# Hybrid decoder layer with product-key experts on eight cores: ScalarE exponents, sample key and value from token tiles, paired scratch rows, later cache copies

### Which function is being tuned?

```python
xn = rms_norm(x); q, k, v, u, gv = split(xn @ w_in)        # q, k normed and rotated
# sample tokens: attention over the 128 cached keys and the new one;
# the oldest cached key is outside the window
k_all = concat([cache_k, k]); v_all = concat([cache_v, v])
attn = softmax([q . k_all / 8, sink]) @ v_all
new_k_sample, new_v_sample = k_all[:, -128:], v_all[:, -128:]
h = x + concat([rms_norm(attn), rms_norm(u * mixed(gv))]) @ w_out
# experts: 16384 of one neuron each, 8 heads, top 16
g = softmax(best16)                                       # best16: the 16 best summed scores
y = h + sum_k g_k * gelu(expert_u[e_k] . xn2) * expert_v[e_k]
```

### Which lines change?

1. `Ge = e ** Gd` on GpSimd becomes `Ge = Exp(Gd)` on ScalarE: in items 7, 10, 13 and 15 of the first stage, then at step 26 of each window that routes a block.
2. The sample's new key and value are no longer stored and read back into row 0 of `KSj` and `VSj`. VectorE computes the new score from `qs` and `ks`, row 0 of `PTs` is zeroed, and the new term is added to numerator and denominator.
3. `UTs` and `Vs` hold pairs of chunks, 4 KB to a partition, in rows of 2048 + 64 elements; they are loaded as 64 pairs through three buffers each (before: 128 chunks, five buffers each). Score loads in the conveyor go through two buffers instead of four.
4. The copies of the cache into `nk_s` and `nv_s` move from item 6 to windows 5 and 7 of the conveyor.

```diff
 (SyncE)
-                if i == 6:
-                    sp.dma_start(out=nk_s[:, 0:127, :], in_=ck[:, 1:128, :]).then_inc(s["ks_st"], 16)
-                    sp.dma_start(out=nv_s[:, 0:127, :], in_=cv[:, 1:128, :]).then_inc(s["ks_st"], 16)
...
-                    sp.wait_ge(s["qks"], each(SPOS))
-                    sp.dma_start(out=nk_s[:, 127, :], in_=kf[0:NS, :]).then_inc(s["ks_st2"], 16)
-                    sp.dma_start(out=nv_s[:, 127, :], in_=vf[0:NS, :]).then_inc(s["ks_st2"], 16)
-                    sp.wait_ge(s["ks_st2"], 32)
-                    sp.wait_ge(s["kv_all"], 32)
-                    sp.dma_start(out=KSj[0:1, :, :], in_=nk_s[:, 127:128, :].rearrange("b j c -> j b c")).then_inc(s["kv_ld"], 16)
-                    sp.dma_start(out=VSj[0:1, :, :], in_=nv_s[:, 127:128, :].rearrange("b j c -> j b c")).then_inc(s["kv_ld"], 16)
                 if i == SPOS:
+                    sp.wait_ge(s["kvnew"], 1)
+                    sp.dma_start(out=nk_s[:, 127, :], in_=knew[0:NS, :]).then_inc(s["ks_st"], 16)
+                    sp.dma_start(out=nv_s[:, 127, :], in_=vnew[0:NS, :]).then_inc(s["ks_st"], 16)
...
+            def load_u(q):
+                if q < NCH // 2:
+                    sp.wait_ge(s[f"UTs_cast{q // 16}"], 128)
+                if q >= NRP:
+                    sp.wait_ge(s["act_ps"], 2 * (q - NRP) + 2)
+                sp.dma_start(out=UTb[q % NRP][:, :, :].rearrange("p c x -> p (c x)"), in_=UTs[q % (NCH // 2), :, 0:2048]).then_inc(s[f"U_ld{q % NRP}"], 16)
...
             for n in range(LAST_STEP):
-                if n >= NR:
-                    load_u(n)
-                    load_v(n)
+                if n >= 2 * NRP and n % 2 == 0:
+                    load_u(n // 2)
+                if n >= 2 * NRP and n % 2 == 1:
+                    load_v(n // 2)
...
-                if k in (0, 2, 4, 6) and w == 0:
+                if k in (0, 2) and w == 0:
                     load_scores(POS[3], k // 2)
-                if k in (22, 24, 26, 28) and w + 4 < NSUB:
+                if k in (9, 13) and w + 3 < NSUB:
+                    load_scores(POS[w + 3], k // 4)
+                if k in (22, 24) and w + 4 < NSUB:
                     load_scores(POS[w + 4], (k - 22) // 2)
...
+                if k == 17 and w == 5:
+                    sp.dma_start(out=nk_s[:, 0:127, :], in_=ck[:, 1:128, :]).then_inc(s["ks_st"], 16)
+                if k == 17 and w == 7:
+                    sp.dma_start(out=nv_s[:, 0:127, :], in_=cv[:, 1:128, :]).then_inc(s["ks_st"], 16)
 (GpSimd)
-                pool.tensor_tensor(out=Ge[0:n, :], in0=etile[0:n, :], in1=Gd[0:n, :], op=ALU.pow).then_inc(s["Ge"], 1)
...
-                    pool.dma_start(out=UTs[k * 4:(k + 1) * 4], in_=UT_d[k * 4:(k + 1) * 4]).then_inc(s[f"UTs_cast{k // 8}"], 16)
+                    pool.dma_start(out=UTs[k * 2:(k + 1) * 2, :, 0:2048].rearrange("c p x -> p c x"), in_=UT_d[k * 2:(k + 1) * 2].rearrange("c p x -> p c x")).then_inc(s[f"UTs_cast{k // 8}"], 16)
 (ScalarE)
+            def gate_exponents(p):
+                n = sub_rows(ORDER[p])
+                act.wait_ge(s["Gd"], p + 1)
+                act.activation(out=Ge[0:n, :], in_=Gd[0:n, :], func=AF.Exp).then_inc(s["Ge"], 1)
...
+                    if n - first_step(w) == 26 and w + 3 < NSUB:
+                        gate_exponents(POS[w + 3])
 (VectorE, sample item)
-                    v.wait_ge(s["kv_ld"], 32)
+                    v.wait_ge(s["kv_all"], 32)
+                    v.wait_ge(s["qks"], each(i))
+                    v.tensor_tensor(out=pv[0:Pn, :]..., in0=qs..., in1=ks..., op=ALU.mult).then_inc(s["pn"], 1)
+                    v.wait_ge(s["pn"], 1)
+                    v.tensor_reduce(out=pnew[0:Pn, :], in_=pv..., axis=AX.X, op=ALU.add).then_inc(s["pn"], 1)
...
+                    v.wait_ge(s["ss_ex"], 2)
+                    v.memset(PTs[0:1, :], 0.0).then_inc(s["pt0"], 1)
...
+                        v.tensor_tensor(out=dk, in0=dk, in1=pnew[0:Pn, kv * 4:(kv + 1) * 4], op=ALU.add).then_inc(s["md"], 1)
+                        v.tensor_tensor(out=num, in0=Ov[:, :, 0:64], in1=num, op=ALU.add).then_inc(s["md"], 1)
```

More of the change, by code:

```diff
@@ L26 @@
 SMP = NT
-NR, LAG = 5, 2
+NRP, LAG = 3, 2
+ROW = 2048 + 64
 NPAIR = 54
@@ L105, with score_buffer, score_loads, before_in_buffer @@
 LEAD_PARTS = (2, 0, 2, 2)
+EXPONENTS = (7, 10, 13)
 FILL = dict([(i, 1 + i % 2) for i in range(5, NT + 1)] + [(NT + 1, 2)])
+def score_buffer(p, u):
+    return u if p < 4 else u % 2
+def score_loads(p, u):
+    return p + 1 if p < 4 else 4 + 2 * (p - 4) + u // 2 + 1
+def before_in_buffer(p, u):
+    if p < 4:
+        return 4 * (p - 1) + u + 1
+    if u >= 2:
+        return 4 * p + u - 1
+    return 4 * (p - 1) + (u + 1 if p == 4 else u + 3)
 class Sems:
@@ L179, in build_nc @@
     wsT_d = din("wsT", [128, 8, 128])
-    UT_d = din("UT", [NCH, 128, 1024])
-    V_d = din("Vv", [NCH, 128, 1024])
+    UT_d = din("UT", [NCH // 2, 128, 2048])
+    V_d = din("Vv", [NCH // 2, 128, 2048])
     y_p = dout("y_p", [TPC, 1024])
@@ L189, in build_nc @@
     ngv_s = dout("ngv_s", [NS, 512])
-    UTs = nc.dram_tensor("UTs", [NCH, 128, 1024], BF16, kind="Internal").ap()
-    Vs = nc.dram_tensor("Vs", [NCH, 128, 1024], BF16, kind="Internal").ap()
+    UTs = nc.dram_tensor("UTs", [NCH // 2, 128, ROW], BF16, kind="Internal").ap()
+    Vs = nc.dram_tensor("Vs", [NCH // 2, 128, ROW], BF16, kind="Internal").ap()
     XTs = nc.dram_tensor("XTs", [NT + 1, 128, 8, 128], BF16, kind="Internal").ap()
@@ L249, in build_nc @@
         T.update(t)
[L250 to L253, removed]
+        t, o = place(nc, o, [("UTb0", [128, 2, 1024], BF16), ("XTr", [128, 8, 768], BF16), ("UTb2", [128, 2, 1024], BF16), ("Vb1", [128, 2, 1024], BF16)])
         T.update(t)
         assert o <= o_small
+        t, _ = place(nc, o_e + 4096, [("UTb1", [128, 2, 1024], BF16)])
+        T.update(t)
         t, o = place(nc, o_small, [(f"{x}b{i}", [128, 8, 128], BF16) for x in "AB" for i in range(2)] + [
@@ L259, in build_nc @@
         assert o <= o_wt, (o, o_wt)
-        t, o = place(nc, max(o_wt + 131072, o_end - 9716), [("hb", [128, 1024], F32), ("Vb2", [128, 1024], BF16), ("Vb4", [128, 1024], BF16)])
+        t, o = place(nc, max(o_wt + 131072, o_end - 9716), [("hb", [128, 1024], F32), ("Vb2", [128, 2, 1024], BF16)])
         T.update(t)
-        t, o = place(nc, max(o, o_end), [("Vb1", [128, 1024], BF16), ("UTb2", [128, 1024], BF16)])
+        t, _ = place(nc, max(o, o_end), [("knew", [128, 128], F32), ("vnew", [128, 128], F32), ("pnew", [128, 8], F32), ("pv", [128, 512], F32)])
+        T.update(t)
+        t, o = place(nc, max(o, o_end), [("Vb0", [128, 2, 1024], BF16)])
         T.update(t)
@@ L276, in build_nc @@
         wqT = [T[f"wqT{i}"] for i in range(4)]
-        KSj, VSj, KSb, KTs, VSa, PTs, OsT = (T[k] for k in ("KSj", "VSj", "KSb", "KTs", "VSa", "PTs", "OsT"))
+        KSj, VSj, KSb, KTs, VSa, PTs, OsT, knew, vnew, pnew, pv = (T[k] for k in ("KSj", "VSj", "KSb", "KTs", "VSa", "PTs", "OsT", "knew", "vnew", "pnew", "pv"))
         WT, WS, XTr, hb = (T[k] for k in ("WT", "WS", "XTr", "hb"))
-        UTb, Vb, HT = [T[f"UTb{i}"] for i in range(NR)], [T[f"Vb{i}"] for i in range(NR)], [T[f"HT{i}"] for i in range(3)]
+        UTb, Vb, HT = [T[f"UTb{i}"] for i in range(NRP)], [T[f"Vb{i}"] for i in range(NRP)], [T[f"HT{i}"] for i in range(3)]
         Ab, Bb, Sb = [T[f"Ab{i}"] for i in range(2)], [T[f"Bb{i}"] for i in range(2)], [T[f"Sb{i}"] for i in range(4)]
@@ L298, in build_nc @@
         F1b = F1[:, :].bitcast(BF16)
-        s = Sems(nc, top, [f"{x}_cast{q}" for x in ("UTs", "Vs") for q in range(4)] + [f"{x}_ld{i}" for x in ("U", "V") for i in range(NR)] + [f"S_ld{i}" for i in range(4)] + [f"XT_ld{i}" for i in range(4)] + [
+        s = Sems(nc, top, [f"{x}_cast{q}" for x in ("UTs", "Vs") for q in range(4)] + [f"{x}_ld{i}" for x in ("U", "V") for i in range(NRP)] + [f"S_ld{i}" for i in range(4)] + [f"XT_ld{i}" for i in range(4)] + [
             "consts0", "consts", "early", "win0", "win1", "win2", "win3", "wout", "in_ld0", "in_ld1", "in_ld2", "in_ld3", "y_st0", "y_st1",
             "wq0", "wq1", "wq2", "wq3", "skT", "wc_ps", "wc_outA", "wc_outD", "R_ps", "R_out", "S_st", "XT_st",
-            "nkp_st", "ks_st", "ks_st2", "kv_all", "kv_ld", "ngv_st",
+            "nkp_st", "ks_st", "kv_all", "ngv_st", "kvnew", "pn", "pn_ex", "pt0",
             "setup_d", "setup_a", "x_sq", "x_rms", "fd", "xn", "xnT_ps", "xnT", "kv_ps", "q_ps", "u_ps", "gv_ps",
@@ L344, in load_scores @@
             def load_scores(p, u):
-                m = ORDER[p]
+                m, b = ORDER[p], score_buffer(p, u)
                 if p >= 1:
-                    sp.wait_ge(s["S_used"], 4 * (p - 1) + u + 1)
-                sp.dma_start(out=Sb[u][0:sub_rows(m), :], in_=Ss[128 * m:128 * m + sub_rows(m), u * 512:(u + 1) * 512]).then_inc(s[f"S_ld{u}"], 16)
+                    sp.wait_ge(s["S_used"], before_in_buffer(p, u))
```

(94 more changed lines are left out.)

8 lines of the change are left out of this document (1 added, 7 removed).

### Where does the old version spend its time?

The page is one execution under the profiler, slowest core; times in us unless marked ns, Lnnn a source line. Parts: engine busy times, 40 slices in busy tenths (PEclk is TensorE's granted clock), DMA queues, the critical chain, the costliest instruction groups (busy, mean ns, idle before and its releaser), DMA issues.

```text
span 3055.6 us, 51947 instructions; the slowest of 8 cores (3018.3 to 3055.6 us)
## 1 busy us (share of the span) xinstructions
PE 2499.2 (82%) x15144; PEld 1349.3 (44%) x15144; DVE 1645.0 (54%) x4908; ACT 923.9 (30%) x1905; POOL 395.6 (13%) x103
## 2 busy tenths in 40 slices
PE   3626463464546789999999999999999999999998
PEld 1312221222222456555555555555555555555543
DVE  3423563656565777755756656667557554331111
ACT  2413332333333433323323323233223333231111
POOL 1000020303020022202112022022022020000000
PEclk7657676676767799999999999999999999999999
DMA  9899888788862588766766667677667666666778
GB/s 176 124 131 125 147 116 114 139 128 146 126 120 68 169 262 269 210 207 210 215 205 215 207 202 222 205 208 220 198 213 218 207 197 198 207 202 208 223 227 266
DMA packets 288844, 569.40 MB, mean 186 GB/s; under 512 B 60672, under 2 KB 65984, under 8 KB 283920
## 3 DMA queue, kind: packets, MB, share of 16 engines
q1 hardware_dynamic: 279472, 488.49, 52.4%
q0 software_dynamic: 9104, 77.60, 20.9%
HBM read 605.27 MB, written 107.48 MB: 233 GB/s over the span
## 4 chain that ended last, share of the span: by engine, by line
PE 74%; DVE 8%; DMA 6%; issue 5%; ACT 5%; another core or an unknown queue 1%; SPq 1%; DVEq 0%; ACTq 0%; POOL 0%; POOLq 0%
PE p_T L737 28%; PE p_O L763 10%; PE p_M L763 9%; PE p_T L763 4%; PE p_F L763 4%; PE p_F L531 4%; PE p_F L693 4%; PE p_M L680 3%; DMA s_UTb<-UTs 3%; PE p_M L595 2%; PE p_T L595 2%; DMA s_win_b<-win 1%; PE p_T L525 1%; ACT L837 1%
## 5 line engine op out<-in xcount | busy, mean ns | idle before, releaser
L737 PE MATMUL p_T<-s_XTr,s_UTb 128*128 128x384 bf16 (+3 forms) x6144 | 1023.5, 310 | 24.4 <-DMA s_UTb<-UTs 21.2
L964 ACT ACTIVATE s_HT<-p_T 128x384 bf16<-128x384 f32 (+3 forms) x768 | 351.5, 458 | 1425.1 <-PE p_T L737 1425.1
L737 PEld LDWEIGHTS p_T<-s_XTr,s_UTb 128*128 128x128 bf16 x6144 | 581.3, 98 | 455.3 <-issue 51.3
L1345 DVE TENSOR_TENSOR s_HT<-s_HT,s_WT 128x128 bf16<-128x128 bf16 (+2 forms) x1024 | 274.0, 288 | 709.3 <-ACT s_HT L964 708.9
L491 POOL TENSOR_TENSOR s_Ge<-s_iotaf,s_Gd 128x128 f32<-128x128 f32 (+1 forms) x17 | 353.2, 20779 | 1411.9 <-DVE s_Gd L1260 1411.9
L763 PE MATMUL p_O<-s_Vb,s_HT 128*128 128x512 bf16 x1536 | 459.4, 381 | 3.0 <-DVE s_hb L1310 3.0
L763 PE MATMUL p_M<-s_Vb,s_HT 128*128 128x512 bf16 x1280 | 416.9, 379 | 2.5 <-DVE s_hb L1310 2.5
L903 ACT CAST s_WT<-p_F 128x512 bf16<-128x512 f32 x512 | 295.5, 580 | 12.0 <-PE p_F L693 11.7
L763 PE MATMUL p_F<-s_Vb,s_HT 128*128 128x512 bf16 x640 | 242.5, 379 | 2.5 <-DVE s_hb L1310 2.5
L763 PE MATMUL p_T<-s_Vb,s_HT 128*128 128x512 bf16 x640 | 242.6, 379 | 0.0
L525 PE MATMUL p_T<-s_identb,s_xn_b 128*128 128x128 bf16 (+1 forms) x280 | 33.7, 296 | 225.0 <-DVE s_xn_b L986 114.4
(11 more groups left out here) (173 smaller groups left out, 2120.4 us busy)
## 6 DMA issues: line engine op xcount, KB each, us to landing
s_UTb<-UTs SPq DMA_DIRECT2D x768, 256.0 KB, 3.9
s_Vb<-Vs SPq DMA_DIRECT2D x768, 256.0 KB, 3.6
UTs<-UT POOLq DMA_DIRECT2D x32, 1024.0 KB, 29.0
Vs<-Vv POOLq DMA_DIRECT2D x32, 1024.0 KB, 35.8
Ss<-s_Sst SPq DMA_DIRECT2D x16, 1024.0 KB, 5.6
s_Sb<-Ss SPq DMA_DIRECT2D x64, 256.0 KB, 4.6
s_xt<-xp SPq DMA_DIRECT2D x17, 512.0 KB, 6.2
y_p<-s_ht SPq DMA_DIRECT2D x16, 512.0 KB, 6.8
```

The source lines that it names most:

```text
L737: mm = pe.matmul(A[:, c0:c1], lhsT=UTb[n % NR][:, dc * 128:(dc + 1) * 128], rhs=XTr[:, dc, base + c0:base + c1], start=(dc == 0), stop=(dc ...
L964: act.activation(out=HT[n % 3][:, c0:c1], in_=A[:, c0:c1], func=AF.Gelu).then_inc(s["gelu"], 1)
L1345: last = v.tensor_tensor(out=hv, in0=hv, in1=WT[:, s0:s1, n % NCH, :], op=ALU.mult)
```

### How long did it take before?

| | us |
|---|---|
| median of 3 runs | 3215.65 |
| lowest and highest | 3059.41, 3432.5 |
| profiled execution, its own time | 3057.12 |
| its span on the slowest core | 3055.6 |
| spans of the eight cores | 3018.3 to 3055.6 |

### What did the forecast say?

An HBM round trip was taken to bound the kernel around the sample item, TensorE the conveyor. 3057 - 36 - 22 - 8 + 6 + 4 = 3001 us, called 2998 us for less crowded DMA queues; range 2968 to 3040 us.

### What happened to the run time?

Faster: a run takes 0.88% less time than it did.

| | before | after |
|---|---|---|
| median of the runs, us | 3059.41 (5 runs) | 3026.98 (5 runs) |
| profiled span of the slowest core, us | 3055.6 | 3024.2 |
| spans of the eight cores, us | 3018.3 to 3055.6 | 3010.3 to 3024.2 |
| start of the last output projection, slowest core, us | 986.0 | 950.5 |
| first conveyor matmul, mean of the eight cores, us | 1008.6 | 989.4 |

The changed kernel takes 0.9912 of the time before (95% interval 0.9884 to 0.9940). That is about 27 us. Disturbed executions are left out of the ratios, so a median beside a ratio can differ from it. All of the gain is in the first stage: over the eight cores the conveyor starts 19.2 us earlier on average and takes as long as before.

A forecast was written before the change was run, and what follows sets the result against it.

The forecast's parts named there:

- two waits of the first stage: First stage: the sample item's round trip through HBM, 36 us off, and ScalarE's score-store wait behind the cache copies, 22 us off.
- the conveyor's terms: Conveyor: paired loads issued earlier give back 8 us; table loads around Exp add 6 us, the moved cache copies 4 us.
- less crowded DMA queues: First stage: less crowded DMA queues may give a few us more, taking the forecast from 3001 to 2998 us.
- so 36 us come off the path: Sample item: transfers of 19.77 and 17.69 us through HBM go; perhaps 2 us of small operations stay.
- With the copies gone I take off 22 us: First stage: cache copies sit ahead of a score store; ScalarE waits 23.5 us for it, TensorE 22.9 us behind; 22 us off.
- GpSimd's power is off the path, so removing it gives nothing by itself: GpSimd's power takes about 21 us but is off the path; removing it alone gains nothing.
- The table loads around Exp: Conveyor: Exp between Gelus loads ScalarE's tables twice, 1.28 us each, in 13 windows; about 1 us slack per step; 6 us added.
- The copies were priced at 4 us: Conveyor: two 1 MB copies pass ahead of expert loads at a DMA share of 0.70; 4 us added for both.
- The feared block of the one issuing queue: Conveyor: score loads and copies block expert loads, TensorE waits some 8 us in 13 windows, about 3120 us; over 2% slower: 0.06.

### Why was the prediction wrong?

The forecast was 2998 us, from 2968 to 3040 us, for a kernel of 3057 us: 36 and 22 us come off two waits of the first stage, the conveyor's terms add 2 us net (8 off, 6 and 4 on), and 3 us come off for less crowded DMA queues. The ratio of 0.9912 (0.9884 to 0.9940) is a gain of 27 us. The direction was right and the time lies in the range, but 27 us is less than half of the 59 us forecast.

**The main cause.** The changed kernel is faster because its casts of the expert tables are moved in 4 KB packets instead of packets of up to 33 KB. While casts are queued, each store and load of SyncE's queue gets one packet for each cast packet. With the cast form put into the old kernel and nothing else, it took 0.9878 of the time (0.9847 to 0.9908), as good as the whole change. With the cast form alone taken out of the changed kernel, the ratio was 0.9979 (0.9951 to 1.0006). With the cast form alone a wait of 23.5 us for a score store, ahead of item 8, is gone: on the slowest core of each kernel item 5 comes 3.9 us earlier and item 8 31.5 us (with the whole change 7.2 and 32.1 us). In the changed kernel the move of the exponents takes that wait away too. There the small packets count because another wait doesn't come: with large packets and no round trip ScalarE waits 55.2 to 61.6 us for the score store of item 2, on every core. The Trainium skill, "DMA: Bandwidth & Descriptors", "Queues, rings and completion order", says that an engine goes round the queue rows packet by packet. The trace agrees, where a packet is what the profile counts as one, here one row of SyncE's transfer: 16 packets against 16 in one window, 88 against 89 in another.

**The term that was too small: "the less crowded DMA queues of the first stage may give a few us more".** The forecast took off 3 us for it. The cast form alone took off 1.2% of the time, some 37 us.

**The step that failed: "so 36 us come off the path".** The price of the round trip was right: the next items came 34.1 us earlier. But the lead shrank to 7.2 us two items later. The casts, 16 MB of them issued from 136 us on, are done at about 306 us in both kernels. The sample item's stores go out from 267 instead of 301 us, into that backlog, and the one of its scores takes 40.70 us; VectorE waits 36.4 us for the scores behind it. With the casts issued one item later the store took 15.98 us and the kernel 0.9805 of the time (0.9787 to 0.9823). With the large packets, taking out the round trip alone made the kernel slower, 1.0085 (1.0066 to 1.0104): ScalarE then waited 60.6 us for a score store. So the round trip was also time in which the other queue caught up.

**"With the copies gone I take off 22 us": wrong reason, and the size came out by luck.** ScalarE's wait of 23.5 us near 491 us for a score store did go, and brought 25 us on the slowest core. But the two copies of the cache were issued at 366.5 and 367.5 us and landed 14.8 and 22.9 us later, a good 70 us before that store went out at 462 us. Moving them alone gave 1.0025 (1.0004 to 1.0046) and left a wait of up to 24.2 us; putting them back into the changed kernel brought no wait. The wait came from large cast packets together with GpSimd's power, and went when either went.

**"GpSimd's power is off the path, so removing it gives nothing by itself": wrong in mechanism.** The power held the next casts back until 440.6 us, so that this batch and the one of 479.5 us left no gap for the store of 462 us. With the exponents alone moved to ScalarE, the casts went out at 423.9 and 477.8 us and no core had the wait. The total hardly moved (0.9981, 0.9937 to 1.0024); the conveyor gave back about 7 us.

**The conveyor terms were right within a few us.** Waits for expert loads fell by 6.4 us on the slowest core and 7.4 us in the mean of the cores (forecast 8). The loads of pairs are the likely reason: in the five profiled kernels with pairs that mean is 12.2 to 18.0 us, in the five with single chunks 19.6 to 25.8 us, with either size of cast packets. The table loads around Exp, 1.28 us each, cost 8.7 us of TensorE's waiting for Gelu (forecast 6). The Trainium skill, "ScalarE: Activation LUTs", "What ACT_TABLE_LOAD costs", gives about 1283 ns for the load itself, and all 14 loads in front of an Exp in the changed kernel show 1283 ns. The copies were priced at 4 us; in the 25 us behind each copy TensorE waited for expert loads 0.1 us on average in the changed kernel, and 0.5 us with the copies alone moved. Why that last kernel was still about 8 us slower than the one before stays open. The conveyor's mean went from 2017.7 to 2017.4 us. The feared block of the one issuing queue, with 3120 us, didn't happen.

**Not tried.** The round trip against the new sample attention, with small packets in both and the backlog out of the way, was not run. So the value of that part in a kernel with later casts stays open. The copies were put back in one run only. The new form of the casts changes three things together: the packet size, the padding of the rows and the order of writing. No run changed the size alone, so that the size is what counts rests on the packet counts.

### What carries over to other kernels?

A wait for a store names the store, not what holds it: ask which queue shares the engines at that moment, count its packets and their size, and look up when the suspected transfer was issued and landed. Before a wait is priced as gain, ask what else was catching up during it, and when that ends; here a queue of casts ended at 306 us however early the items came. In this kernel, background transfers did best in small packets (0.9878 alone), issued late enough that less of them was queued before a store that somebody waits for (0.9805 with the rest of the change).

### What did the runs show of the hardware?

- Two queues shared the DMA engines packet for packet, not byte for byte. Against cast packets of 33 KB the other queue moved 0.07 to 0.14 MB in each 6 us from 172 to 202 us (the old kernel with the new sample attention alone); against 4 KB packets it moved 0.18 to 0.83 MB in each 6 us of the same stretch (the changed kernel), with 115 packets to 110 from 180 to 186 us.
- The casts themselves lost little by the small packets: the share of the engines that GpSimd's queue took went from 20.9% to 21.6% of the span for the same 77.60 MB, and a cast of `UT` landed in 31.7 instead of 29.0 us (median).
- Small rows were slow beside the casts: in the changed kernel the transposed tile of the 16-row sample item, 1,024 rows of 32 bytes and 32 KB in all, took 41.2 us to store beside casts of 4 KB packets; those of the two 128-row items before it, 256 KB each, took 22.2 and 16.0 us.
